# The final layer norm taken into the last two experts of a routed mixture

## The chip, the cores and the metric

One core of a Trainium2 chip. The metric is the device time of one execution in microseconds (us), the median of the runs of a kernel. Below, PE is TensorE, DVE is VectorE, ACT is ScalarE, POOL is GpSimd and SP is SyncE.

## The reference

The kernel computes one layer of a diffusion trunk for 2048 latent tokens of width 1024: a modulation, a windowed attention with a layer norm, and then a mixture of 16 experts with a residual sum and a second layer norm. The part that matters here, shortened:

```python
def expert_choice_ffn(t, router, w1, w3, w2):
    cap = 2 * n // N_EXPERTS                       # 256 tokens for each expert
    aff = softmax(t @ router)
    gate, idx = lax.top_k(swapaxes(aff, 1, 2), cap)
    xg = t[idx]
    hid = silu(xg @ w1[e]) * (xg @ w3[e])          # inner width 2048
    y = (hid @ w2[e]) * gate
    return zeros.at[idx].add(y)                    # a token can be in several experts
# x <- LN(alpha * x + gate2 * moe(modulate(x)));   LN over the 1024 columns, then * ln2_g + ln2_b
```

A token's row can be normalised only after every expert that chose it has added to it.

## The kernel before

Up to 1339 us of the profile, modulation, projection and attention run. Attention leaves in DRAM the modulated tokens with their affinities (`tok_scr`) and the residual rows (`res_scr`, 2048 x 1024). `choice` then searches the 256th best affinity of each expert while the first weights load.

`experts` goes over the 16 experts. `run` writes expert 0 and expert 15 out and loops over the others. The weights of an expert are 12 pieces of 2 MB (`ExpertWeights.load`, L1099, on SP's queue, three buffers, each load after VectorE has read the buffer); each piece is two half pieces, so that an expert has 24 steps `u`. In each step ScalarE rounds a half piece to `w_hi` and VectorE subtracts it to get `w_lo` (L1107), both for half piece u + 3 and both once TensorE has used half piece u (a ring of three buffers); TensorE multiplies half piece u in three products per block (L1563). Steps 0 to 15 make the inner values in the accumulators A and B, steps 16 to 19 the first 512 output columns in A, and 20 to 23 the last 512 in B. Each engine has one written-out order of work per step: activation, transposes, the weighing of the output (`weigh`, L1434) and so on stand before the conversion of their step.

POOL gathers the 256 rows of an expert in two indirect transfers (L1375), a row block of 128 each. The weighted rows `y` go to `res_scr` with two indirect accumulating transfers (L1391), the next expert's only after these have landed. Columns 0 to 511 of `y` are written in step 20, columns 512 to 1023 at step 0 of the next expert; behind the last expert by `weigh(LAST, 1)` (L1486).

`final_norm` (L1571) is a block of its own behind a barrier. It loads all 2048 rows in four groups of four tiles (a tile is 128 rows), takes moments on VectorE (L1661 to L1667), the power -1/2 on POOL (L1636), normalises on ScalarE (L1643), multiplies by the gain on VectorE (L1654), adds the bias on POOL (L1630), and SP stores each tile (L1617).

Of the kernel before, what the change touches and what calls it, by code (L numbers as in the profile page):

```python
# [19 lines left out]
F32 = mybir.dt.float32  # L20
F32R = mybir.dt.float32r
# [1101 lines left out]
def choice(nc, d, io, scratch, const, stream, aff, slot_of, tables):  # L1123
# [11 lines left out]
    with ExitStack() as ctx:  # L1135
# [23 lines left out]
        made, same_made, aff_turned, aff_moved = sem("made4"), sem("same_made"), sem("aff_turned"), sem("aff_moved")  # L1159
        branched, counted, summed, judged = sem("branched"), sem("counted"), sem("summed4"), sem("judged")  # L1160
        widened, best_turned, best_done = sem("widened"), sem("best_turned"), sem("best_done")
        masks_done, count_done, above_summed, missing_done = sem("masks_done"), sem("count_done"), sem("above_summed"), sem("missing_done")
        ranked, early_done, chosen_done, placed, slots_mid, slots_done = (sem("ranked"), sem("early_done"), sem("chosen_done"),
                                                                          sem("placed"), sem("slots_mid"), sem("slots_done"))
# [7 lines left out]
        def _(sp):  # L1172
# [3 lines left out]
            sp.wait_ge(row_loaded, 16)  # L1176
# [10 lines left out]
        def _(pool):  # L1187
            pool.memset(ones[:], 1.0).then_inc(made, 1)
# [9 lines left out]
        def _(dve):  # L1198
# [6 lines left out]
            dve.wait_ge(aff_turned, 1)  # L1205
# [20 lines left out]
            dve.tensor_copy(best_wide[:], option[NB % 2][:, 3:4].broadcast_to([P, P])).then_inc(widened, 1)  # L1226
            dve.wait_ge(best_turned, 1)
            dve.tensor_copy(best[:], ps_a[:, 0:d.E]).then_inc(best_done, 1)
            dve.wait_ge(best_done, 1)
# [3 lines left out]
            with nc.allow_low_precision(reason="counts up to 16 are exact"):  # L1233
                dve.tensor_reduce(count[:], above[:].rearrange("p t e -> p e t"), AX_X, ALU.add).then_inc(count_done, 1)
            dve.wait_ge(above_summed, 1)
            dve.tensor_scalar(missing[:], ps_n[0][:, 0:d.E], -1.0, float(d.CAP), ALU.mult, ALU.add).then_inc(missing_done, 1)
            dve.wait_ge(missing_done, 1)
            dve.wait_ge(ranked, 1)
            dve.tensor_tensor(early[:], ps_r[:, 0:NE].rearrange("p (t e) -> p t e", e=d.E), over_tiles(missing[:]),
                              ALU.is_le).then_inc(early_done, 1)  # L1240
            dve.wait_ge(early_done, 1)
            dve.tensor_tensor(early[:], early[:], equal[:], ALU.mult).then_inc(early_done, 1)
            dve.wait_ge(early_done, 2)
            dve.tensor_tensor(chosen[:], early[:], above[:], ALU.add).then_inc(chosen_done, 1)
            dve.wait_ge(placed, 1)
            dve.tensor_tensor(slot_of[:], ps_r[:, 0:NE].rearrange("p (t e) -> p t e", e=d.E), chosen[:],
                              ALU.mult).then_inc(slots_mid, 1)
            dve.wait_ge(slots_mid, 1)
# [3 lines left out]
        def _(pe):  # L1252
# [11 lines left out]
            last.then_inc(aff_turned, 1)  # L1264
# [22 lines left out]
def experts(nc, d, io, scratch, const, stream, slot_of, tables):  # L1287
# [10 lines left out]
    with ExitStack() as ctx:  # L1298
# [466 lines left out]
```

## Time and profile before

| | us |
|---|---|
| median of 3 runs | 3738.34 |
| lowest, highest | 3737.51, 3739.59 |
| the profiled execution's own time | 3738.6 |
| its span, first to last instruction | 3736.9 |
| TensorE busy in it | 3451.0 |
| VectorE, ScalarE, POOL busy | 2050.6, 1497.7, 784.0 |

The span is what the trace covers; what lies around it is 1.7 us. A busy share says only how much of the span an engine has an instruction in work; which engine sets the time of a stretch is read from that stretch.

### The profile page before, as it was taken

How to read it: one execution, taken by the hardware profiler on the slowest of the kernel's cores; microseconds unless marked ns; L12 is line 12 of the kernel's file. 1: busy time of each engine (PE TensorE's matmuls, PEld its weight loads, DVE VectorE, ACT ScalarE, POOL GpSimd, SP SyncE). 2: the span in 40 equal slices, each digit the busy share in tenths (PEclk: the TensorE clock that was granted, in tenths of full speed). 3: DMA queues.
4: the chain of work that ended last, by engine and by line, in shares of the span. 5: the costliest groups of instructions: out<-in, count | busy, mean ns of one | idle time of the engine just before them, and what ended most of it. 6: DMA issues, size and time to landing. Idle time of an engine off the chain costs nothing. (4 is left out here: it accounts for less than half of the span.)

```text
span 3736.9 us, 49071 instructions
## 1 busy us (share of the span) xinstructions
PE 3451.0 (92%) x17312; PEld 2752.4 (74%) x17312; DVE 2050.6 (55%) x2332; ACT 1497.7 (40%) x1834; POOL 784.0 (21%) x590
## 2 busy tenths in 40 slices
PE   4999779999999839999999999999999999999990
PEld 1888657777777628888888888888888888888870
DVE  2555466666666545555555555555555555555546
ACT  1223255555555414344344344333333333333331
POOL 2343125555555520000000000000000000000005
PEclk8999889999999959999999999999999999999995
DMA  7345532333333234656656656656656656656525
GB/s 243 125 160 172 180 91 88 102 97 98 92 101 98 72 124 169 203 180 202 203 180 204 203 180 205 203 180 204 203 180 204 203 180 204 203 180 204 195 98 196
DMA packets 339617, 617.37 MB, mean 165 GB/s; under 512 B 17988, under 2 KB 104036, under 8 KB 337508
## 3 DMA queue, kind: packets, MB, share of 16 engines
q1 hardware_dynamic: 313448, 569.69, 44.9%
q0 software_dynamic: 9216, 33.82, 4.1%
q10 hardware_dynamic: 16896, 13.11, 1.2%
q8 instruction: 34, 0.56, 0.1%
q14 instruction: 23, 0.19, 0.0%
HBM read 543.54 MB, written 73.04 MB: 165 GB/s over the span
## 5 line engine op out<-in xcount | busy, mean ns | idle before, releaser
L1118 DVE TENSOR_TENSOR w_lo<-raw,w_hi 128x2048 fp32r<-128x2048 f32 x384 | 880.1, 2292 | 1048.2 <-ACT w_hi L1115 1048.2
L1115 ACT ACTIVATE w_hi<-raw 128x2048 fp32r<-128x2048 f32 x384 | 735.5, 1915 | 1349.7 <-PE ps_a L1563 715.5
L1391 POOL DMA_INDIRECT res_scr<-y,index_out x32 | 73.0, 2282 | 1846.9 <-DVE y L1440 1726.8
L1563 PE MATMUL ps_b<-w_hi,xt_hi 128*128 128x512 f32 x1024 | 408.4, 399 | 0.0
L1563 PE MATMUL ps_a<-w_hi,xt_hi 128*128 128x512 f32 x1024 | 405.8, 396 | 0.0
L1563 PE MATMUL ps_a<-w_lo,xt_hi 128*128 128x512 f32 x1024 | 404.5, 395 | 0.0
L1563 PE MATMUL ps_b<-w_lo,xt_hi 128*128 128x512 f32 x1024 | 404.4, 395 | 0.0
L1563 PE MATMUL ps_a<-w_hi,xt_lo 128*128 128x512 f32 x1024 | 404.4, 395 | 0.0
L1563 PE MATMUL ps_b<-w_hi,xt_lo 128*128 128x512 f32 x1024 | 404.2, 395 | 0.0
L886 DVE TENSOR_TENSOR pt_lo<-ps_pt,pt_hi 128x512 fp32r<-128x512 f32 x320 | 219.3, 689 | 154.0 <-ACT pt_hi L788 152.1
L872 DVE TENSOR_REDUCE neg_max<-ps_s 128x1 f32<-128x641 f32 x256 | 209.9, 820 | 118.3 <-PE ps_s L980 118.1
L788 ACT ACTIVATE pt_hi<-ps_pt 128x512 fp32r<-128x512 f32 x320 | 191.0, 598 | 208.1 <-PE ps_pt L990 204.4
L740 POOL TENSOR_SCALAR prob<-prob,inv 128x641 f32<-128x641 f32 x256 | 201.2, 806 | 345.6 <-DVE inv L879 345.6
L780 ACT ACTIVATE prob<-ps_s,neg_max 128x641 f32<-128x641 f32 x256 | 203.2, 794 | 139.8 <-DVE neg_max L872 139.8
L1563 PEld LDWEIGHTS ps_a<-w_hi,xt_lo 128*128 128x128 f32 x1024 | 191.9, 187 | 47.0
L1563 PEld LDWEIGHTS ps_b<-w_hi,xt_lo 128*128 128x128 f32 x1024 | 191.9, 187 | 46.8
L1563 PEld LDWEIGHTS ps_a<-w_hi,xt_hi 128*128 128x128 f32 x1024 | 191.9, 187 | 46.4 <-DVE xt_lo L1356 0.2
L1563 PEld LDWEIGHTS ps_a<-w_lo,xt_hi 128*128 128x128 f32 x1024 | 192.0, 188 | 46.2
L1563 PEld LDWEIGHTS ps_b<-w_hi,xt_hi 128*128 128x128 f32 x1024 | 192.1, 188 | 44.8
L1563 PEld LDWEIGHTS ps_b<-w_lo,xt_hi 128*128 128x128 f32 x1024 | 192.2, 188 | 44.5
L1563 PE MATMUL ps_a<-w_hi,ht_hi 128*128 128x512 f32 x512 | 202.0, 394 | 0.0
L1563 PE MATMUL ps_b<-w_hi,ht_hi 128*128 128x512 f32 x512 | 200.5, 392 | 0.0
(220 smaller groups left out, 6305.2 us busy)
## 6 DMA issues: line engine op xcount, KB each, us to landing
raw<-in_moe_w SPq DMA_DIRECT2D x192, 2048.0 KB, 8.0
k_in<-kt_scr SPq DMA_DIRECT2D x64, 384.0 KB, 4.2
ada_raw<-in_ada_w SPq DMA_DIRECT2D x16, 1024.0 KB
qt_scr<-qt_out SPq DMA_DIRECT2D x16, 1024.0 KB, 4.6
q_in<-qt_scr SPq DMA_DIRECT2D x64, 256.0 KB, 3.6
v_in<-v_scr SPq DMA_DIRECT2D x64, 192.0 KB, 3.7
ada_raw<-in_ada_w SPq DMA_DIRECT2D x4, 2048.0 KB, 17.4
x_in<-in_x SPq DMA_DIRECT2D x16, 512.0 KB, 5.7
```

Source lines behind the costliest of these rows:

```text
L740: last = pool.tensor_scalar(prob[pg][:, h, :], prob[pg][:, h, :], inv[pg][:, h:h + 1], 1.0, ALU.mult, ALU.mult)
L780: act.activation(prob[g][:, h, :], ps_s[h % 2][:, W0:C1 + 1], ACT.Exp, bias=neg_max[g % 2][:, h:h + 1], accum_out=total[g][:, h:h + 1]).th ...
L788: act.activation(pt_hi[b][:], ps_t[b][:], ACT.Copy).then_inc(pt_hi_done, 1)
L872: dve.tensor_reduce(neg_max[g % 2][:, h:h + 1], ps_s[h % 2][:, W0:C1 + 1], AX_X, ALU.max, negate=True).then_inc(maxed, 1)
L886: dve.tensor_tensor(pt_lo[b][:], ps_t[b][:], pt_hi[b][:].bitcast(F32), ALU.subtract).then_inc(pt_lo_done, 1)
L1115: eng.activation(self.w_hi[b][:], src, ACT.Copy).then_inc(self.w_hi_done, 1)
L1118: eng.tensor_tensor(self.w_lo[b][:], src, self.w_hi[b][:].bitcast(F32), ALU.subtract).then_inc(self.w_lo_done, 1)
L1391: pool.indirect_dma_start(scratch["res"], bass.IndirectOffsetOnAxis(ap=index_out[s][:], axis=0), y[:, s, :], None, compute_op=ALU.add).the ...
L1563: last = pe.matmul(acc[:, s, :], x[:, k0 + k, rows], w[b][:, k, :], start=(first and k == 0 and i == 0), stop=(stop and k == KH - 1 and i ...
```

## The change

`final_norm` is gone. Its work is done in `experts`, in 18 tiles: 0 to 15 are the rows in order, 16 and 17 (`near`) are the 256 rows that expert 14 chose. Experts 0 and now also 14 and 15 are written out, 1 to 13 loop. Tiles 0 to 8 are taken in expert 14, at its steps 6, 8, ..., 22, from `res_scr` without expert 14's sums; tiles 9 to 15 in expert 15 at steps 4, 6, ..., 16, after expert 14's scatter; tiles 16 and 17 at its steps 18 and 20. Expert 14's scatter waits until tiles 0 to 8 are loaded and finished by POOL. The rows of expert 14 are gathered by index after tile 15, normalised like a tile and stored over the earlier rows by index. The rows of expert 15 aren't scattered to `res_scr` any more: the rest of each row is gathered, added to `y`, normalised in place, and stored by index after the near rows are in.

For a tile, VectorE takes moments after its conversion of the step, POOL makes scale and shift, ScalarE normalises one step later after its own conversion, and POOL multiplies by the gain and adds the bias. SP's load of a tile, and the store of the tile three earlier, stand between its weight loads. Four tile buffers are used, two of them in the place of `one_hot`. `minus_half` and the two rows of gain and bias are made in `choice`; several semaphores there are merged. In the last step of expert 15 TensorE finishes row block 0 before row block 1.

The diff, cut:

```diff
@@ choice
+            for row, src in (("row_g", "ln2_g"), ("row_b", "ln2_b")):
+                sp.dma_start(tables[row][:], io[src].broadcast_to([P, d.D])).then_inc(row_loaded, 16)
+            pool.memset(tables["minus_half"][:], -0.5)
...
@@ experts
+    RT = 4
+    NN = d.NT + NS
+    NEARLY = NN // 2
+    TILE_AT = {6 + 2 * t if t < NEARLY else SUBS + 4 + 2 * (t - NEARLY): t for t in range(NN)}
...
             body(0, True)
-            with eng.Fori(1, LAST) as e:
+            with eng.Fori(1, LAST - 1) as e:
                 body(e, True)
+            body(LAST - 1, True)
             body(LAST, False)
+        def tile_at(e, u):
+            return TILE_AT.get(SUBS * (e - LAST + 1) + u) if isinstance(e, int) and e >= LAST - 1 else None
...
@@ experts, sync
+            def load_tile(t):
...
+                if t == 0:
+                    sp.wait_ge(indexed, d.E)
+                    sp.wait_ge(scattered, 16 * NS * (LAST - 1))
+                if t == NEARLY:
+                    sp.wait_ge(scattered, 16 * NS * LAST)
+                wait(sp, tile_stored[t % RT], loads_before(t))
+                sp.dma_start(tiles[t % RT], scratch["res"][t * P:(t + 1) * P, :]).then_inc(tile_loaded[t % RT], 16)
+            def store_tile(t):
...
+                sp.wait_ge(affine_done, 2 * t + 2)
+                sp.dma_start(out[0, t * P:(t + 1) * P, :], tiles[t % RT]).then_inc(tile_stored[t % RT], 16)
+            def body(e, more):
                 for n in range(stream.PIECES):
...
+                    for u in (2 * n, 2 * n + 1):
+                        t = tile_at(e, u - 4)
+                        if t is not None:
+                            if t >= RT - 1:
+                                store_tile(t - RT + 1)
+                            load_tile(t)
...
@@ experts, gpsimd
+            def finish_tile(t):
+                pool.wait_ge(var_done, t + 1)
+                pool.tensor_tensor(rstd[:, t:t + 1], var_eps[:, t:t + 1], minus_half[:], ALU.pow).then_inc(scales, 1)
+                pool.wait_ge(scales, 2 * t + 1)
+                pool.tensor_tensor(shift[:, t:t + 1], neg_mean[:, t:t + 1], rstd[:, t:t + 1], ALU.mult).then_inc(scales, 1)
+                pool.wait_ge(norm_done, t + 1)
+                pool.tensor_tensor(tiles[t % RT], tiles[t % RT], row_g[:], ALU.mult).then_inc(affine_done, 1)
+                pool.wait_ge(affine_done, 2 * t + 1)
+                pool.tensor_tensor(tiles[t % RT], tiles[t % RT], row_b[:], ALU.add).then_inc(affine_done, 1)
...
+            def finish_last():
+                pool.wait_ge(gate_done, d.E)
+                for s in range(NS):
+                    pool.indirect_dma_start(xg[:, s, 0:d.D], None, scratch["res"],
+                                            bass.IndirectOffsetOnAxis(ap=index_out[s][:], axis=0)).then_inc(rest_gathered, 16)
+                for t in range(NEARLY, d.NT):
+                    finish_tile(t)
+                    if t >= d.NT - 1:
+                        for s in range(NS):
+                            gather_near(s)
+                for s in range(NS):
+                    finish_tile(d.NT + s)
+                    store_near(s)
+                pool.wait_ge(near_stored, 16 * NS)
+                for s in range(NS):
+                    t = NN + s
+                    pool.wait_ge(var_done, t + 1)
+                    pool.tensor_tensor(rstd[:, t:t + 1], var_eps[:, t:t + 1], minus_half[:], ALU.pow).then_inc(scales, 1)
+                for s in range(NS):
+                    pool.wait_ge(fixed, 2 * s + 2)
+                    pool.indirect_dma_start(out[0], bass.IndirectOffsetOnAxis(ap=index_out[s][:], axis=0),
+                                            y[:, s, :], None).then_inc(fixed_stored, 16)
...
                 pool.wait_ge(index_kept, e + 1)
+                if not more:
+                    finish_last()
+                    return
+                if isinstance(e, int) and e == LAST - 1:
+                    for t in range(NEARLY):
+                        finish_tile(t)
+                    for b in range(RT):
+                        pool.wait_ge(tile_loaded[b], 16 * len(range(b, NEARLY, RT)))
                 pool.wait_ge(y_done, 2 * NS * (e + 1))
...
@@ experts, scalar (after the conversion of the step)
+                    t = tile_at(e, u - 1)
+                    if t is not None:
+                        act.wait_ge(scales, 2 * t + 2)
+                        act.activation(tiles[t % RT], tiles[t % RT], ACT.Identity, scale=rstd[:, t:t + 1],
+                                       bias=shift[:, t:t + 1]).then_inc(norm_done, 1)
...
@@ experts, vector
+            def sum_rows(c, s):
+                cols = slice(c * BANK, (c + 1) * BANK)
+                dve.scalar_tensor_tensor(out=y[:, s, cols], in0=ps["AB"[c]][:, s, :], scalar=gate[:, s:s + 1],
+                                         in1=row_g2[:, cols], op0=ALU.mult, op1=ALU.mult).then_inc(y_done, 1)
+                dve.wait_ge(y_done, 2 * NS * LAST + NS * c + s + 1)
+                dve.tensor_tensor(y[:, s, cols], y[:, s, cols], xg[:, s, cols], ALU.add).then_inc(rest_added, 1)
...
                     if u == Y0:
                         dve.wait_ge(gate_done, e + 1)
-                        weigh(e, 0)
+                        if more:
+                            weigh(e, 0)
+                        else:
...
+                            dve.wait_ge(rest_gathered, 16 * NS)
+                            for s in range(NS):
+                                sum_rows(0, s)
+                            for s in range(NS):
+                                dve.wait_ge(rest_added, s + 1)
+                                last = dve.bn_stats(stats[:, 2 + s, 0, :], y[:, s, 0:BANK])
...
+                    t = tile_at(e, u)
+                    if t is not None:
+                        take_tile(t)
             run(dve, body)
-            weigh(LAST, 1)
+            for s in range(NS):
+                t = NN + s
+                dve.wait_ge(half_rows, s + 1)
+                sum_rows(1, s)
+                dve.wait_ge(rest_added, NS + s + 1)
+                take_moments(t, 2 + s, [(1, y[:, s, BANK:2 * BANK])])
+                dve.wait_ge(var_done, t + 1)
+                dve.scalar_tensor_tensor(out=y[:, s, :], in0=y[:, s, :], scalar=neg_mean[:, t:t + 1], in1=row_g[:],
+                                         op0=ALU.add, op1=ALU.mult).then_inc(fixed, 1)
+                dve.wait_ge(fixed, 2 * s + 1)
+                dve.wait_ge(scales, 2 * NN + s + 1)
+                dve.scalar_tensor_tensor(out=y[:, s, :], in0=y[:, s, :], scalar=rstd[:, t:t + 1], in1=row_b[:],
+                                         op0=ALU.mult, op1=ALU.add).then_inc(fixed, 1)
...
@@ trunk
-        final_norm(nc, d, io, scratch, const, out)
```

`take_tile` waits for the tile's load (for a near tile, for its gather) and calls `take_moments`: two `bn_stats` of 512 columns, `bn_aggr`, and two one-column operations for the negated mean and the variance with epsilon. `store_near` waits for `affine_done` of its tile and for all sixteen tile stores.

## Rows read from the trace of the kernel before

**Rows 1.** The page, part 1: busy time of each engine, share, instructions.
```profile
PE 3451.0 (92%) x17312; PEld 2752.4 (74%) x17312; DVE 2050.6 (55%) x2332; ACT 1497.7 (40%) x1834; POOL 784.0 (21%) x590
```
**Rows 2.** Busy time by stretch: us, then busy us, granted clock, DMA share, GB/s.
```profile
3365.10:3505.00 139.90, 139.72 (x658) 113.76 (x657) 73.94 (x48) 55.69 (x41) 7.88 (x7) 1.00 0.58 195
3504.90:3637.60 132.70, 130.41 (x581) 105.75 (x579) 60.20 (x37) 46.97 (x33) 5.95 (x4) 1.00 0.41 135
3637.60:3652.00 14.40, 0.00 (x0) 0.00 (x0) 0.00 (x0) 0.00 (x0) 3.13 (x2) 0.60 0.43 73
3652.00:3737.00 85.00, 0.00 (x0) 0.00 (x0) 64.38 (x76) 18.54 (x16) 52.29 (x21) 0.50 0.54 210
```
**Rows 3.** The timeline behind the last matmul: start, us, engine, line, operation.
```profile
3635.44 1.41 DVE L1440 SCALAR_TENSOR_TENSOR y<-ps_b,gate,row_g 128x512 f32<-128x512 f32 x2 [12.01 <-PE ps_b L1563]
3652.03 0.39 SPq L1606 DMA_DIRECT2D r_in<-res_scr  x1
```
**Rows 4.** The end of the experts' block (L1298) on POOL, by line; durations in ns.
```profile
L1298 POOLq DRAIN  x1: 5299/5299/5299, 3646.5 to 3646.5; - x1
```
**Rows 5.** The timeline of ScalarE and VectorE in the last two experts.
```profile
3573.03 1.92 ACT L1115 ACTIVATE w_hi<-raw 128x2048 fp32r<-128x2048 f32 x1 [3.69 <-PE ps_a L1563]
3578.63 1.91 ACT L1115 ACTIVATE w_hi<-raw 128x2048 fp32r<-128x2048 f32 x1 [3.68 <-PE ps_a L1563]
3602.80 1.92 ACT L1115 ACTIVATE w_hi<-raw 128x2048 fp32r<-128x2048 f32 x1 [3.78 <-PE ps_a L1563]
3608.24 1.92 ACT L1115 ACTIVATE w_hi<-raw 128x2048 fp32r<-128x2048 f32 x1 [3.52 <-PE ps_a L1563]
...
3494.99 2.29 DVE L1118 TENSOR_TENSOR w_lo<-raw,w_hi 128x2048 fp32r<-128x2048 f32 x1 [3.06 <-ACT w_hi L1115]
3517.31 2.29 DVE L1118 TENSOR_TENSOR w_lo<-raw,w_hi 128x2048 fp32r<-128x2048 f32 x1 [3.31 <-ACT w_hi L1115]
3598.15 2.30 DVE L1118 TENSOR_TENSOR w_lo<-raw,w_hi 128x2048 fp32r<-128x2048 f32 x1 [2.01 <-ACT w_hi L1115]
3610.26 2.29 DVE L1118 TENSOR_TENSOR w_lo<-raw,w_hi 128x2048 fp32r<-128x2048 f32 x1 [3.15 <-ACT w_hi L1115]
```
**Rows 6.** Norm operations by line (least/median/most ns) and by group (busy us, mean ns).
```profile
L1654 DVE TENSOR_TENSOR r_in<-r_in,row_g x16: 1210/2496/3362, 3673.7 to 3725.8; 128x1024 f32 x16
L1630 POOL TENSOR_TENSOR r_in<-r_in,row_b x16: 2333/3238/3321, 3675.1 to 3731.3; 128x1024 f32 x16
L1675 DVE COPY scale<-rstd x4: 170/2299/2299, 3666.8 to 3715.8; 128x4 f32<-128x4 f32 x4
L731 POOL TENSOR_TENSOR rstd<-var_eps,minus_half x16: 558/566/585, 575.8 to 1318.7; 128x1 f32<-128x1 f32 x16
...
L1661 DVE BATCH_NORM_STATS2 stats<-r_in 128x6 f32<-128x512 f32 x32 | 19.4, 676 | 24.5 <-DMA r_in<-res_scr 24.5
L1643 ACT ACTIVATE r_in<-r_in,shift,scale x16 | 18.5, 1229 | 83.5 <-DVE shift L1677 83.5
L1665 DVE BATCH_NORM_AGGREGATE mean_var<-stats 128x2 f32<-128x12 f32 x16 | 1.6, 163 | 0.0
L1667 DVE TENSOR_SCALAR var_eps<-mean_var 128x4 f32<-128x4 f32 x4 | 0.7, 170 | 0.1
```
**Rows 7.** The weight loads (KB, us to landing), and the norm's first loads by stretch.
```profile
raw<-in_moe_w SPq DMA_DIRECT2D x192, 2048.0 KB, 8.0
...
3653.50:3660.00 6.50, 0.00 (x0) 0.00 (x0) 0.00 (x0) 0.00 (x0) 0.00 (x0) 0.50 0.99 379
```
**Rows 8.** Expert 14's scatter on POOL's timeline, and all scatters' landing.
```profile
3504.91 1.62 POOL L1391 DMA_INDIRECT res_scr<-y,index_out  x1 [114.92 <-DVE y L1440]
3518.46 1.31 POOL L1383 COPY index_out<-index 128x1 uint32<-128x1 uint32 x2 [8.61 <-DMA res_scr<-y,index_out]
...
DMA to landing us min/median/max: 6.1/6.8/11.7
```
**Rows 9.** The gathers of an expert's rows (L1375): issue to landing.
```profile
DMA to landing us min/median/max: 4.3/5.1/8.0
```

More of the change, by code:

```diff
@@ L1310, in experts @@
         y = sb("y", [P, NS, d.D])
-        one_hot = sb("one_hot", [P, d.NT, d.CAP], F16)
+        spare = sb("spare", [P, 2, d.D])
+        one_hot = spare[:].bitcast(F16).rearrange("p a (b c) -> p (a b) c", c=d.CAP)
+        tiles = [spare[:, b, :] for b in range(2)] + [sb(f"tile{b}", [P, d.D])[:] for b in range(2, RT)]
+        row_g, row_b, minus_half = tables["row_g"], tables["row_b"], tables["minus_half"]
+        stats = sb("stats6", [P, 4, 2, 6])
+        mean_var = sb("mean_var6", [P, NN + NS, 2])
+        var_eps = sb("var_eps6", [P, NN + NS])
+        neg_mean = sb("neg_mean6", [P, NN + NS])
+        rstd = sb("rstd6", [P, NN + NS])
+        shift = sb("shift6", [P, NN])
+        index_near = [sb(f"index_near{s}", [P, 1], U32) for s in range(NS)]
         slots, token, row_g2 = tables["slots"], tables["token"], tables["row_g2"]
@@ new lines, in gather_near, with store_near @@
+            def gather_near(s):
+                t = d.NT + s
+                pool.wait_ge(tile_stored[t % RT], loads_before(t))
+                pool.indirect_dma_start(tiles[t % RT], None, scratch["res"],
+                                        bass.IndirectOffsetOnAxis(ap=index_near[s][:], axis=0)).then_inc(near_loaded[s], 16)
+            def store_near(s):
+                t = d.NT + s
+                pool.wait_ge(affine_done, 2 * t + 2)
+                for b in range(RT):
+                    pool.wait_ge(tile_stored[b], 16 * len(range(b, d.NT, RT)))
+                pool.indirect_dma_start(out[0], bass.IndirectOffsetOnAxis(ap=index_near[s][:], axis=0),
+                                        tiles[t % RT], None).then_inc(near_stored, 16)
@@ L1387, in body @@
                 pool.wait_ge(index_kept, e + 1)
+                if not more:
+                    finish_last()
+                    return
+                if isinstance(e, int) and e == LAST - 1:
+                    for t in range(NEARLY):
+                        finish_tile(t)
+                    for b in range(RT):
+                        pool.wait_ge(tile_loaded[b], 16 * len(range(b, NEARLY, RT)))
                 pool.wait_ge(y_done, 2 * NS * (e + 1))
@@ L1558, in body @@
                     pe.wait_ge(w_lo_done, n + 1)
-                    for k in range(KH):
-                        for s in range(NS):
+                    order = [(k, s) for k in range(KH) for s in range(NS)]
+                    if not more and u == SUBS - 1:
+                        order = [(k, s) for s in range(NS) for k in range(KH)]
+                    for k, s in order:
                             rows = slice(s * P, (s + 1) * P)
```

225 lines of the change are left out of this document (86 added, 139 removed).

## Prediction

> **What bounds the kernel now.** I read the page's totals first, then the stretches of the end, then its timeline. TensorE is busy 92% of the span and the granted clock in the experts is 1.00 [rows 1, 2]. By stretches [rows 2], an inner expert takes 139.9 us with TensorE busy 139.72; the last one 132.7 (130.41 busy, until the multiply waiting for it starts at 3635.44 [rows 3]). While experts run nothing but TensorE sets the time. After 3635.44 comes a tail of 101.5 us (span 3736.9) without TensorE: the last scatter and its end, 3635.4 to 3652.0, and the final layer norm, 3652.0 to 3736.9 [rows 2, 3]. So the change can win at most the tail less what must follow the last matmul, and pays with every microsecond for which it starves TensorE in the last two experts.
>
> **What goes.** All 85 us of the norm's own block go, and its barrier: 5.3 us of POOL drain behind the last scatter [rows 4]. The last scatter's two accumulating transfers become two gathers of 1 to 3 us of POOL early in the last expert, an addition on VectorE and two plain stores. The last weight piece multiplies its 24 products in another order, at no cost: row block 0 is complete 2.7 us (half of 5.44) before the end.
>
> **The spread work, tiles 0 to 15.** Each tile is due every second step, 11.2 us (ScalarE's conversions, which start when TensorE lets a buffer go, stand 5.60 apart in the first 16 steps, 5.44 in the last 8 [rows 5]). Per tile: VectorE 2 x 0.68 + 0.16 + two small operations of 0.17 and hand-overs = 2.05 us; ScalarE 1.23; POOL 0.57 for the power, the one-column product between 0.17 (a small one on VectorE) and 0.57 (I take 0.3), and two 128x1024 products at 2.34 alone, up to 3.32 beside VectorE = 5.6 to 7.5 [rows 6]. None fills 11.2. The engines' shares leave room: VectorE 73.94 and ScalarE 55.69 of 139.9, POOL 7.79 [rows 2]. ScalarE loads no table for the same Identity form in the norm of before [rows 6]: its line has no load beside it, and none is charged.
>
> VectorE and POOL block one another: VectorE's 128x1024 product took 1.21 alone and 3.36 beside POOL, and a 4-column copy 2.30 instead of 0.17 [rows 6]. So a weight conversion (2.29) can start up to 2.34 later. Cover: it is finished 4.25 us after TensorE let go of a buffer (1.92 ScalarE, 2.29 VectorE [rows 5]), and TensorE needs it two steps (11.2) after; 6.95 us are free, against 2.34 + 2.05 = 4.4. Cost on TensorE: 0, and without that cover 18 x 4.4 = 79 us. The Trainium skill, GPSIMD Engine Reference, section 1 Specifications, says that GpSimd's SBUF interfaces are shared with VectorE and contend with its instructions that have two SBUF inputs, not only with its two-port modes; these rows agree. By its Advanced Engine Details, section VectorE Performance Modes, it is the two-port instructions that GpSimd blocks; if it were these alone, the blocks of the end below would go and the forecast would be some 7 us lower, on rival B's side; VectorE's 3.36 is that of a product with two inputs and speaks against it.
>
> DMA: 2 MB of weights land in 8.0 us of every 11.2; a large load alone moves 379 GB/s [rows 7], so 0.5 MB in and 0.5 MB out are about 1.4 us each and fit. Tile loads and stores stand in SP's queue between weight loads. SP now waits there for the product of tile t-3 (about 1 to 3 us late) and, at tile 9, for expert 14's scatter. That scatter is POOL's, behind nine tiles: tile 8 is taken behind the conversion of 3494.99 [rows 5], which POOL's addition for tile 7 pushes to 3496.8, so moments at 3501.1, scales 3502, ScalarE 3503.3, two products 3508.2. The scatter then starts 3.3 us later than the 3504.91 of before, and two scatters take 13.6 us until POOL sees them [rows 8]: 3521.8. Weight piece 5 of the last expert, due after the conversion of 3517.31 [rows 5], at 3519.6, goes out 2.2 us late and is first used five steps (28 us) after. Cost 0. Expert 14 leaves the loop and is written out; experts 14 and 15 step alike in the trace of before though only 15 is outside it [rows 2, 5], cost 0. The renamed semaphores and two row loads of 0.5 MB in the choice stage lie beside 45 us of search: 0 (bound +-2).
>
> **The end, where it costs.** Times on the clock of before. Tile 15 is taken in step 16. VectorE's conversion there starts 3598.15 [rows 5], plus 1.65 wait for POOL (tile 14's addition) and 2.3: 3602.1; moments 2.05: 3604.1; power and shift 0.9 and hand-over: 3605.1; ScalarE 1.23: 3606.3; POOL waits for the conversion of step 17 until 3607.5; two products 4.7: 3612.3. Only then does POOL issue the gather of expert 14's rows. A gather lands 4.3 to 8.0 us after issue, median 5.1 [rows 9]: 3616.7 to 3620.4; I take 3619, as two are issued in a row. VectorE, in order, has waited for it since step 18's conversion (3610.26 + 2.0 + 2.3 = 3614.6), and all its later work stands behind: 4.4 us.
> Then moments to 3621.1 and conversion 22 to 3623.4, under TensorE's need of it, 3635.4 - 2 x 5.44 = 3624.5. Step 20 now holds, ahead of conversion 23, the first half of the last rows: 2 x 0.70 (weigh), 2 x 0.65 (add the gathered rest: a 512-column form not in the trace, between half of 1.21 and half of 3.36 = 1.68), 2 x 0.68 statistics = 4.1, and the additions wait for POOL's two products of tile 16: about 3.1. So 3630.6, conversion 23 at 3632.9, needed 3630.0: **TensorE loses 2.9**, ends at 3638.3.
> Tile 17: moments to 3635.0, scales 3636, ScalarE 3637.1, POOL mult 3639.5; VectorE's long product of row block 0 gets in between (1.2): 3640.9; addition 3643.3; second indirect store issued 3643.4, landing 6.1 to 11.7, median 6.8 for the accumulating form [rows 8], the only row for a plain one: 3650.2. POOL waits for that before it makes block 0's scale (0.57): 3650.9. VectorE: second product 1.2 (3652.2); then block 1, which stands behind it in order: 0.70 + 0.65 + 0.68 + 0.16 + 0.34 + 0.5 hand-overs = 3.0 (3655.2); power 3655.9 beside the first product (3656.5), second product 3657.8. POOL issues the last store: 1.6 (3659.4). It is in memory 6.8 after issue, 3664.7. POOL's drain took 5.3 us after a landed scatter [rows 4]: either it overlaps the landing (3665) or follows it (3670). Middle: 3667.4, span shorter by 69.5.
> Against the profiled execution's own 3738.6: 3669.1; its 3738.6 is 0.3 above the median 3738.34, so **3669**.
>
> **Rivals.**
> B, the second pass over expert 14's rows is hidden: the gather lands by 3616, no TensorE loss, near rows stored before they are wanted. Then 3635.4 + 3.0 (block 1) + 0.6 + 1.2 + 1.2 (products, power beside) + 1.6 issue = 3642.4 (with hand-overs), landing or drain 5.2 to 10.5: 3647.6 to 3653; time about 3652. For: gathers of 4.3 exist. Against: the chain of tile 15 leaves POOL no earlier issue.
> C, the gather or the stores cost more: it takes as long as a scatter is seen to (13.6 for two [rows 8]): lands 3626, VectorE is stuck 11 us, conversion 22 late by 6, all behind it moves: +7 to +12, about 3679. For: both gathers share POOL with products; against: SP issues its last weight load at step 14, so that only tile stores are left beside them.
> D, the slower side: VectorE's queue becomes the bound of experts 14 and 15. Mechanism: each tile's POOL products and moments delay conversions past the 6.95 us of cover. Price: full 4.68 + 2.05 = 6.7 us per tile, 18 x 6.7 = 121, less the 69.5 won: +51, 3790. It decides from 3.9 us of TensorE lost per tile. Against: VectorE idles 66 of 139.9 us [rows 2]; a 4.4 us delay is under the cover.
> E, it doesn't take the norm off the tail: POOL falls behind its 11.2 us pace, tiles remain when TensorE ends. Four left at 7.5 us each: +30, 3699. It needs over 11.2 a tile where the dearest rows give 7.5.
>
> **Chances.** Forecast 0.60 (own range 3660 to 3679), B 0.13, C 0.18, E 0.05, D 0.04. The range 3652 to 3688 leaves out D, E and the ends of B and C. A measurement of this kernel can tell about 0.2% (7 us) from no change: faster 0.95, within 0.01, slower 0.04.
>
> **What would show it.** Expert 14 stays at 139.9 with TensorE busy throughout. In step 18 of the last expert the waits show VectorE's statistics on the near gather for 3 to 6 us. TensorE pauses once, before piece 23, for 1 to 5 us. In the chain that ended last: near store, power, VectorE's products of both blocks, last store, drain. The last matmul ends near 3638 and the span near 3667. No pause before piece 23 makes B right; a pause in expert 14 or in steps 5 to 17 makes D's start; loads of tile 9 landing after step 4 would break the SP step.

## The result, and the profile after

The changed kernel takes 3644.78 us (median of 4 runs, 3643.91 to 3646.57) against 3738.94 (4 runs, 3737.51 to 3739.59) for the kernel before beside it: a ratio of 0.9749 [0.9735, 0.9763], 94 us faster. The forecast was 3669 with a range of 3652 to 3688. The sign and the bulk of the gain were foreseen; the time lies 24 us under the forecast and 7 under the range.

The profiled execution took 3644.52 us, with a span of 3642.8. Its total of each engine, to be read against [rows 1]:

```profile
PE 3433.2 (94%) x17312; PEld 2755.1 (76%) x17312; DVE 2050.1 (56%) x2364; ACT 1499.9 (41%) x1836; POOL 867.1 (24%) x652
```

TensorE runs the same 17312 matmuls in 17.8 us less. The norm's change gives it no reason to. Three stretches of after, an inner expert, experts 14 and 15 together, and what stands behind the last matmul (columns as in [rows 2]):

```profile
2946.00:3086.00 140.00, 139.98 (x671) 115.08 (x668) 74.05 (x49) 56.88 (x41) 7.22 (x6) 1.00 0.59 199
3344.59:3620.74 276.15, 270.17 (x1239) 221.36 (x1237) 188.25 (x180) 123.69 (x91) 154.68 (x88) 0.99 0.69 235
3620.80:3642.80 22.00, 0.00 (x0) 0.00 (x0) 10.34 (x15) 0.00 (x0) 8.18 (x7) 0.60 0.17 72
```

In 140 us of an inner expert, far from any edit, 671 matmuls are recorded, where 140 us of before hold 659. Such counts are rough; the period, from one expert's gate to the next, is the measure: 139.77 us before and 138.45 after, as the mean of the 13 that follow expert 1's gate. In experts 14 and 15 TensorE is idle for 276.15 - 270.17 = 6.0 us. The tail is 22 us where [rows 2, 3] had 101.5.

The times that divide the span are VectorE's copy of the gate, one in each expert, and the last matmul. Before they are:

```profile
1405.11 0.16 DVE L1463 COPY gate<-xg 128x2 f32<-128x2 f32 x1
3364.43 0.17 DVE L1463 COPY gate<-xg 128x2 f32 x1
3635.02 0.39 PE L1563 MATMUL ps_b<-w_hi,ht_lo 128*128 128x512 f32 x1
```

and after:

```profile
1403.55 0.16 DVE L1623 COPY gate<-xg 128x2 f32<-128x2 f32 x1
3344.59 0.17 DVE L1623 COPY gate<-xg 128x2 f32<-128x2 f32 x1
3620.34 0.40 PE L1750 MATMUL ps_b<-w_hi,ht_lo 128*128 128x512 f32 x1
```

Expert 0's gate comes 1.6 us earlier (over all runs the start of that stage lay in a band of some 6 us, so no cause is given). From there to expert 14's gate the 14 periods take 1941.0 where they took 1959.3: 18.3 us gained in experts that the diff leaves alone. From expert 14's gate to the last matmul, 276.2 against 271.0: 5.2 lost. So TensorE ends 14.7 us earlier, at 3620.7, where a later end (3638.3) was forecast.

Each step of an expert multiplies 24 products out of one weight buffer, and the spacing of ScalarE's conversions (L1115), which TensorE paces, is a step. Before: 5.60 in steps 0 to 15, 5.44 in steps 16 to 23 [rows 5]. After, two conversions paced by steps of the first kind and two by steps of the second, in expert 13:

```profile
3130.17 1.92 ACT L1115 ACTIVATE w_hi<-raw 128x2048 fp32r<-128x2048 f32 x1 [3.52 <-PE ps_b L1750]
3135.61 1.92 ACT L1115 ACTIVATE w_hi<-raw 128x2048 fp32r<-128x2048 f32 x1 [3.52 <-PE ps_a L1750]
...
3165.17 1.92 ACT L1115 ACTIVATE w_hi<-raw 128x2048 fp32r<-128x2048 f32 x1 [3.83 <-PE ps_a L1750]
3170.77 1.92 ACT L1115 ACTIVATE w_hi<-raw 128x2048 fp32r<-128x2048 f32 x1 [3.68 <-PE ps_a L1750]
```

The two have changed places: 16 steps now take 5.44, and 8 take 5.60. That is 8 x 0.16 = 1.3 us an expert.

The waits of experts 14 and 15 that matter (who waited for whom: us in total, times, longest):

```profile
ACT spare L1546 <- POOL shift L1449: 35.3, 7, 8.3
ACT tile L1546 <- POOL shift L1449: 17.4, 4, 5.6
...
PE ps_et L1691 <- DVE hid L1631: 4.8, 2, 2.4
DVE stats L1578 <- DMA spare<-res_scr,index_near: 4.3, 1, 4.3
...
PE ps_b L1750 <- DVE w_lo L1118: 1.2, 1, 1.2
```

The forecast had the last two (4.4 on the near gather, and a pause ahead of piece 23). It had neither ScalarE's 52.7 us behind POOL's `shift`, nor TensorE's two waits for `hid`. The first of these two can be followed in the timeline. VectorE and POOL:

```profile
3420.68 2.81 DVE L1118 TENSOR_TENSOR w_lo<-raw,w_hi 128x2048 fp32r<-128x2048 f32 x1
...
3429.24 3.34 DVE L1118 TENSOR_TENSOR w_lo<-raw,w_hi 128x2048 fp32r<-128x2048 f32 x1 [1.07 <-ACT w_hi L1115]
...
3434.18 2.28 DVE L1118 TENSOR_TENSOR w_lo<-raw,w_hi 128x2048 fp32r<-128x2048 f32 x1
3436.38 1.22 DVE L1631 TENSOR_TENSOR hid<-ps_b,act_out 128x1024 f32<-128x1024 f32 x1
```

```profile
3417.01 4.34 POOL L1453 TENSOR_TENSOR tile<-tile,row_b 128x1024 f32<-128x1024 f32 x1
3421.31 2.60 POOL L1447 TENSOR_TENSOR rstd<-var_eps,minus_half 128x1 f32<-128x1 f32 x1
3423.98 0.19 POOL L1449 TENSOR_TENSOR shift<-neg_mean,rstd 128x1 f32<-128x1 f32 x1
3425.53 2.42 POOL L1451 TENSOR_TENSOR tile<-tile,row_g 128x1024 f32<-128x1024 f32 x1 [1.35 <-ACT tile L1546]
```

and ScalarE, then TensorE:

```profile
3424.21 1.24 ACT L1546 ACTIVATE tile<-tile,shift,rstd 128x1024 f32<-128x1024 f32 x1 [4.39 <-POOL shift L1449]
3425.35 1.01 ACT L1534 ACTIVATE act_out<-ps_a 128x1024 f32<-128x1024 f32 x1
3426.26 1.07 ACT L1389 ACTIVATE ht_hi<-ps_et 128x512 fp32r<-128x512 f32 x2
3427.21 1.93 ACT L1115 ACTIVATE w_hi<-raw 128x2048 fp32r<-128x2048 f32 x1
...
3437.66 0.90 PE L1691 MATMUL ps_et<-ident,hid 128*128 128x128 f32 x3 [2.39 <-DVE hid L1631]
```

Read in order of cause. POOL's addition for one tile runs 4.34 beside VectorE. The next tile's one-column power, 0.56 alone [rows 6], falls into VectorE's conversion of 3420.68 and lasts 2.60, until just behind that conversion's end. ScalarE's pass waits 4.39 for `shift`, and ScalarE's queue stands behind it: the activation, the fills of the hidden layer and the weight conversion of 3427.21 follow one on another with no wait of their own. So VectorE's conversion starts at 3429.24 and, beside POOL's products, takes 3.34 for 2.29; the tile's moments and one more conversion go before `hid`, and TensorE stands for 2.39. At the end of that pause the granted clock falls:

```profile
3437.00:3439.60 2.60, 1.94 (x9) 1.95 (x10) 0.60 (x1) 2.42 (x2) 1.25 (x2) 0.59 0.99 284
3439.60:3441.00 1.40, 1.40 (x5) 1.10 (x4) 0.68 (x1) 1.40 (x3) 1.32 (x2) 0.54 1.04 388
```

Both stretches mix the two levels: from 3437.6 to 3440 it is 0.50 of 2.4 GHz, the lower level of 1.2, and from 3441 on 1.00 again. The other wait for `hid`, at 3579.05, was as long (2.43) and shows 1.00 behind it. Nor does the fall come with the first pause in every run: in e7_after_tail below that pause is 2.46 and the clock stays at 1.00.

The tail, what sets its end:

```profile
3624.14 1.72 POOL L1468 DMA_INDIRECT out_x<-spare,index_near  x1 [0.30 <-POOL spare L1453]
3628.26 0.57 POOL L1489 TENSOR_TENSOR rstd<-var_eps,minus_half 128x1 f32<-128x1 f32 x1 [2.41 <-DMA out_x<-spare,index_near]
3628.94 1.28 DVE L1670 SCALAR_TENSOR_TENSOR y<-y,rstd,row_b 128x1024 f32<-128x1024 f32 x1 [4.01 <-POOL rstd L1489]
...
3635.77 0.97 POOL L1492 DMA_INDIRECT out_x<-y,index_out  x1 [0.72 <-DVE y L1670]
```

```profile
L1308 POOLq DRAIN  x1: 6997/6997/6997, 3635.5 to 3635.5; - x1
L1308 SPq COMPARE_BRANCH  x1: 38/38/38, 3639.1 to 3639.1; - x1
```

POOL sees the near store 4.1 us after its issue. SP, which waits for the last stores, goes on at 3639.1, 3.3 after the last issue (3635.77), but POOL's drain ends at 3642.5. The drain follows the landing by some 3.4 us.

### The profile page after: what moved, and what is told of

It is laid out like the page before. It is cut to its first block, busy times and chain, and to the rows that moved or that the text cites. A ratio compares the mean times of both kernels' runs of the same rounds, so it can differ in the third digit from the quotient of the medians.

```text
span 3642.8 us, 48743 instructions
## 1 busy us (share of the span) xinstructions
PE 3433.2 (94%) x17312; PEld 2755.1 (76%) x17312; DVE 2050.1 (56%) x2364; ACT 1499.9 (41%) x1836; POOL 867.1 (24%) x652
## 4 chain that ended last, share of the span: by engine, by line
PE 57%; DVE 2%; POOL 1%; ACT 1%; issue 1%; DMA 0%; POOLq 0%; DVEq 0%; ACTq 0%
PE ps_a L1750 27%; PE ps_b L1750 27%; PE ps_et L1691 2%; DVE w_lo L1118 1%; POOL rstd L1447 0%; ACT w_hi L1115 0%; PE ps_i L1681 0%; DVE stats L1578 0%; DMA xg<-tok_scr,index 0%; POOL tile L1453 0%; DMA spare<-res_scr,index_near 0%; POOL tile L1451 0%; POOL spare L1451 0%; POOL spare L1453 0%; DVE y L1601 0%
## 5 line engine op out<-in xcount | busy, mean ns | idle before, releaser
L1118 DVE TENSOR_TENSOR w_lo<-raw,w_hi 128x2048 fp32r<-128x2048 f32 x384 | 896.7, 2335 | 971.1 <-ACT w_hi L1115 971.1
L1115 ACT ACTIVATE w_hi<-raw 128x2048 fp32r<-128x2048 f32 x384 | 735.6, 1916 | 1275.3 <-PE ps_a L1750 676.6
L780 ACT ACTIVATE prob<-ps_s,neg_max 128x641 f32<-128x641 f32 x256 | 203.2, 794 | 139.9 <-DVE neg_max L872 139.8
```

Source lines behind the costliest of these rows:

```text
L780: act.activation(prob[g][:, h, :], ps_s[h % 2][:, W0:C1 + 1], ACT.Exp, bias=neg_max[g % 2][:, h:h + 1], accum_out=total[g][:, h:h + 1]).th ...
L1115: eng.activation(self.w_hi[b][:], src, ACT.Copy).then_inc(self.w_hi_done, 1)
L1118: eng.tensor_tensor(self.w_lo[b][:], src, self.w_hi[b][:].bitcast(F32), ALU.subtract).then_inc(self.w_lo_done, 1)
```

## The experiments

Two questions: what made the inner experts faster, and where TensorE and the tail differ from the forecast. A 32-byte tensor `gap` ahead of another shifts the start of every tensor after it; nothing reads it. A period is the time from one expert's gate to the next, averaged over inner experts. The starts in the partition, modulo 256 bytes, from each program's allocation (the two weight buffers, the transposed input `xt`, the hidden layer `ht`), with the steps measured:

| kernel | weights | xt | ht | steps 0 to 15 | steps 16 to 23 |
|---|---|---|---|---|---|
| before | 224 | 192 | 224 | 5.60 | 5.44 |
| after | 224 | 224 | 0 | 5.44 | 5.60 |
| e1_before_xt32 | 224 | 224 | 0 | 5.44 | 5.60 |
| e2_before_w0 | 0 | 0 | 32 | 5.44 | 5.60 |
| e3_after_oldplace | 224 | 0 | 32 | 5.60 | 5.60 |
| e4_after_all32 | 224 | 224 | 32 | 5.44 | 5.60 |
| e5_after_ht96 | 224 | 224 | 96 | 5.44 | 5.60 |
| e6_after_ht224 | 224 | 224 | 224 | 5.44 | 5.44 |

**Before, with `xt` moved by 32 bytes.** The kernel before, with nothing of the norm changed:

```diff
+        gap_a = sb("gap_a", [P, 8])
         (ahead of xt_hi)
```

> The kernel before with one unused 32-byte tile put in front of xt_hi, nothing else. xt_hi and xt_lo then start at 32 modulo 64 bytes of a partition, as in the changed kernel, and ht_hi and ht_lo at 0 modulo 64, as there; before it was the other way round; w_hi and w_lo stay at 32. Theory P (placement): a product whose stationary tile starts at 0 modulo 64 costs 5.60 us per step of 24 and one at 32 costs 5.44. So steps 0 to 15 fall from 5.60 to 5.44, steps 16 to 23 rise from 5.44 to 5.60, an expert falls from 139.8 to 138.5, and the time is 3738.9 - 16 x 1.28 = 3718. Rival Q (the faster inner experts come from the rewritten order, the shorter loop or the merged semaphores): the time stays 3739 and the steps keep 5.60 and 5.44.

Measured: 3717.15 us, ratio 0.9941 [0.9924, 0.9957]. 21.5 us go with one unused tensor, as theory P expected (3718), and an inner period is 138.38. So the change holds two effects, the placement (3738.6 to 3717.2) and the norm (3717.2 to 3644.8, 72.4).

**Before, with the weights moved too.**

```diff
+        gap_w = sb("gap_w", [P, 8])
         (ahead of w_hi)
+        gap_a = sb("gap_a", [P, 8])
         (ahead of xt_hi)
```

> The kernel before with 32 unused bytes in front of w_hi and 32 in front of xt_hi: w_hi and w_lo now start at 0 modulo 64, xt at 0, ht at 32. Theory P1 (only the stationary operand's place counts): steps 0 to 15 stay at 5.60, steps 16 to 23 at 5.44, time 3739. Rival P2 (what counts is that stationary and moving operand have the same place modulo 64): steps 0 to 15 fall to 5.44, steps 16 to 23 rise to 5.60, time 3718. Rival P3 (the moving operand's place counts too, each at 0 costs): all steps 5.60 or more, time 3759 or more.

Measured: 3717.12 (2 runs), 0.9941 [0.9922, 0.9961]. Theory P1 (3739) fell and rival P2 held. All three start elsewhere, the steps are those of e1: it is the place of `xt` and `ht` relative to the weights that counts, not a start of its own.

**After, with `xt` and `ht` moved by 32 bytes.**

```diff
+        gap_a = sb("gap_a", [P, 8])
         (ahead of xt_hi)
```

> The changed kernel with 32 unused bytes in front of xt_hi: xt starts at 0 and ht at 32 modulo 64, as in the kernel before. Theory P: an inner expert takes 139.8 again, all 16 lose 1.28, the time is 3644.8 + 20.5 = 3665, which is what the spread norm is worth alone: 74 us against the kernel before. The steps of the last two experts have 0.16 more cover, so TensorE's lost time there may fall by up to 2 us. Rival Q: 3645.

Measured: 3680.0, 0.9839 [0.9822, 0.9855]; 3665 was expected. The 16 steps of `xt` became slow as forecast, but the 8 of `ht`, now at 32, stayed slow. All 24 at 5.60:

```profile
3140.92 1.92 ACT L1115 ACTIVATE w_hi<-raw 128x2048 fp32r<-128x2048 f32 x1 [3.69 <-PE ps_b L1751]
3146.52 1.92 ACT L1115 ACTIVATE w_hi<-raw 128x2048 fp32r<-128x2048 f32 x1 [3.69 <-PE ps_a L1751]
...
3164.19 1.92 ACT L1115 ACTIVATE w_hi<-raw 128x2048 fp32r<-128x2048 f32 x1 [3.69 <-PE ps_b L1751]
3169.79 1.92 ACT L1115 ACTIVATE w_hi<-raw 128x2048 fp32r<-128x2048 f32 x1 [3.69 <-PE ps_a L1751]
```

So both rules modulo 64 fell, the one of the expectation (the place of one operand) and P2 of the run before (starts equal modulo 64): 32 and 224 are equal by it and slow.

**After, with `ht` alone moved by 32 bytes.**

```diff
+        gap_b = sb("gap_b", [P, 8])
         (ahead of ht_hi)
```

> The changed kernel with 32 unused bytes in front of ht_hi: xt and ht both start at 32 modulo 64. Theory P: steps 16 to 23 fall from 5.60 to 5.44, 1.28 an expert, 20.5 in all, less what the last two experts can't take (they are held up by POOL and ScalarE as it is, up to 2.6): 3624 to 3627. Rival Q: 3645.

Measured: 3647.87, 0.9756 [0.974, 0.9772]: no gain, the same miss by the same rule.

**After, with `ht` moved by 96 and by 224 bytes.** These tell 128 from 256:

```diff
+        gap_b = sb("gap_b", [P, 24])      (e6: [P, 56])
```

> The changed kernel with 96 unused bytes in front of ht_hi: ht_hi and ht_lo start at 96 modulo 256, w_hi and w_lo at 224, xt at 224. The steps of the runs so far fit one rule: 5.44 us where stationary and moving operand start at the same place, 5.60 where not, but not whether the place is taken modulo 128 or 256. Theory P128: 96 and 224 are the same modulo 128, steps 16 to 23 fall from 5.60 to 5.44, time about 3645 - 20.5 + up to 3 = 3625 to 3628. Rival P256: steps stay at 5.60, 3645.

> The changed kernel with 224 unused bytes in front of ht_hi: ht starts at 224 modulo 256 as xt, w_hi and w_lo do. P128 and P256 both: all 24 steps of the inner experts at 5.44, 1.28 us less an expert, 3625 to 3628 (the last two experts are held up by POOL, ScalarE and VectorE and may not take their share of 2.6). Rival, place is not what counts: 3645.

Measured: 3640.59 (2 runs), 0.9737 [0.9719, 0.9755], steps of `ht` still 5.60, as rival P256 had it. Its 4 us against after are not in the steps of `ht`: 2.1 are there at expert 14's gate, and 1.9 come behind it (274.3 against 276.2), where TensorE has the same waits (4.7 and 1.0) but the granted clock stays at 1.00 and TensorE is busy for 268.5 us instead of 270.2. And 3631.58, 0.9712 [0.9697, 0.9727], 13 us less than after, with `ht` at 5.44:

```profile
3169.40 1.92 ACT L1115 ACTIVATE w_hi<-raw 128x2048 fp32r<-128x2048 f32 x1 [3.44 <-PE ps_a L1751]
3174.84 1.91 ACT L1115 ACTIVATE w_hi<-raw 128x2048 fp32r<-128x2048 f32 x1 [3.53 <-PE ps_b L1751]
```

```profile
3335.18 0.17 DVE L1624 COPY gate<-xg 128x2 f32<-128x2 f32 x1
3611.08 0.39 PE L1751 MATMUL ps_b<-w_hi,ht_lo 128*128 128x512 f32 x1
```

Its period is 137.43, 1.0 us under after's and not the expected 1.28. The expected 3625 to 3628 was missed by 4: from expert 0's gate (1408.48) the 14 periods take 1926.7, 14.3 us less than after's where 14 x 1.28 = 17.9 were expected, and the last two experts (276.3 against 276.2) gave nothing. There TensorE idled 6.9 us instead of 6.0, and the granted clock fell twice. Expert 0's gate came 4.9 us later than in after; that explains why the profiled execution (3635.78) was the slowest of the four, but not the median. All eight kernels fit one rule: 24 products take 5.44 us when the two operands start at the same place modulo 256 bytes, and 5.60 in the others, which are 32, 64, 128 or 224 bytes apart modulo 256. It is not modulo 512: in the kernel before, `w_hi` starts at 80864 and `ht_hi` at 168672, 256 apart modulo 512, and its steps take 5.44. Why is open; no run here looks inside.

**The order of the tail.** POOL makes both scales ahead of its wait for the near stores; VectorE does both blocks' first product ahead of their second (cut):

```diff
-                pool.wait_ge(near_stored, 16 * NS)
                 for s in range(NS):
                     t = NN + s
                     ...
+                pool.wait_ge(near_stored, 16 * NS)
...
-                dve.wait_ge(fixed, 2 * s + 1)
+            for s in range(NS):
+                t = NN + s
+                dve.wait_ge(fixed, s + 1)
```

> The changed kernel with the end in another order: POOL makes the scales of both last row blocks before it waits for the near rows' store, and VectorE takes the moments and the first product of both blocks before the second product of either. Theory T (the end waits for the near store, and block 1's work stands behind it): in the changed kernel the near store is in 3628.2, the last store is issued 3635.8. Without block 1 behind it the last store can be issued at 3628.3 + 1.4 + 0.3 = 3630.0, 5.8 us earlier: 3639. Rival: the order of VectorE's work doesn't matter because the end of the last stores and POOL's drain do: 3645, at most 1 us less.

Measured: 3642.59 (5 runs), 0.9742 [0.9729, 0.9756]: 2.2 less, 5.8 expected. 2.2 is little beside the spread of the runs (3640.62 to 3643.99, after 3643.91 to 3646.57); the tail shows the effect better, and fell from 22.1 to 18.8. The stores then wait for VectorE:

```profile
3629.02 2.47 DVE L1672 SCALAR_TENSOR_TENSOR y<-y,rstd,row_b 128x1024 f32<-128x1024 f32 x2
3631.08 1.29 POOL L1492 DMA_INDIRECT out_x<-y,index_out  x1 [2.70 <-DVE y L1672]
```

The wait for the near store was real, but behind it stood VectorE's own sequence for both blocks, which now sets the issue of the last store, 11.7 us behind the last matmul instead of 15.0.

**POOL's products nearly gone.** They take 8 of the 1024 columns; gain and bias of the others are left out:

```diff
-                pool.tensor_tensor(tiles[t % RT], tiles[t % RT], row_g[:], ALU.mult)
+                pool.tensor_tensor(tiles[t % RT][:, 0:8], tiles[t % RT][:, 0:8], row_g[:, 0:8], ALU.mult)
```

and the same for `row_b`.

> The changed kernel in which POOL multiplies and adds only 8 of the 1024 columns of each tile, so gain and bias are left out for the rest of the columns of tiles 0 to 17. Theory L (TensorE's lost time in the last two experts comes from POOL: its two long products delay its power of the next tile and VectorE's conversions, ScalarE waits for the scale with the activation behind it): TensorE loses nothing in expert 14, which takes 138.5 instead of about 141.0, and about 3 us less in expert 15, and the near rows' gather and stores come about 5 us earlier: 3645 - 2.5 - 3 - 5 = 3634 or a little more. Rival M (moments on VectorE in front of its conversions, or the tile's ScalarE pass, cost the time): TensorE's loss stays, only the end gains: 3640.

Measured: 3632.44, 0.9713 [0.9698, 0.9728]. Experts 14 and 15 from the gate to the last matmul, in e1 (no spread norm at all), and in this kernel:

```profile
3346.04:3614.18 268.14, 268.11 (x1239) 220.13 (x1237) 132.91 (x84) 103.07 (x73) 13.04 (x10) 1.00 0.51 169
```

```profile
3349.63:3617.94 268.31, 268.31 (x1239) 220.09 (x1238) 167.67 (x185) 123.52 (x91) 57.28 (x90) 1.00 0.71 243
```

After's row above has 276.15 and 270.17. The same 1239 matmuls: without POOL's products TensorE loses 0.2 us, with them 8.0 us, 6.0 of it idle and 2.1 in busy time, where the clock fell. Gathers, loads, stores, moments, scales and ScalarE's pass are all still there, so POOL's 128x1024 products are what TensorE pays for. The small operations tell how. By shape, in the last two experts, after:

```profile
L1447 POOL TENSOR_TENSOR rstd<-var_eps,minus_half 128x1 f32<-128x1 f32 x18 | 28.1, 1561 | 64.1 <-DVE var_eps L1584 64.1
...
L1118 DVE TENSOR_TENSOR w_lo<-raw,w_hi 128x2048 fp32r<-128x2048 f32 x46 | 122.1, 2655 | 70.2 <-ACT w_hi L1115 70.2
```

and here:

```profile
L1118 DVE TENSOR_TENSOR w_lo<-raw,w_hi 128x2048 fp32r<-128x2048 f32 x50 | 114.6, 2292 | 105.3 <-ACT w_hi L1115 105.3
...
L1447 POOL TENSOR_TENSOR rstd<-var_eps,minus_half 128x1 f32<-128x1 f32 x18 | 10.0, 554 | 136.8 <-DVE var_eps L1584 136.8
```

Without the products conversions keep their 2.29 and VectorE is idle when the power runs, so all 18 take 0.55; with them VectorE is behind, starts a conversion as soon as it has a tile's variance, and the mean power takes 1.56. The tail is 15.7 us: the near store goes out at 3611.18, before the last matmul. In spans that is 7.8 us in the last two experts and 6.4 in the tail, less a start of expert 0 that was 5.3 later.

**Gain and bias on VectorE.** It computes the tile with two operations of two inputs; POOL keeps the power, and ScalarE's pass and `shift` go (cut):

```diff
-                pool.tensor_tensor(tiles[t % RT], tiles[t % RT], row_g[:], ALU.mult)
-                pool.tensor_tensor(tiles[t % RT], tiles[t % RT], row_b[:], ALU.add)
+                dve.scalar_tensor_tensor(out=tiles[t % RT], in0=tiles[t % RT], scalar=neg_mean[:, t:t + 1],
+                                         in1=row_g[:], op0=ALU.add, op1=ALU.mult)
+                dve.scalar_tensor_tensor(out=tiles[t % RT], in0=tiles[t % RT], scalar=rstd[:, t:t + 1],
+                                         in1=row_b[:], op0=ALU.mult, op1=ALU.add)
```

> The changed kernel in which VectorE makes gain and bias of the 18 tiles itself, as it does for the last rows: behind the moments (x - mean) * gain, and, when POOL's power is there, * scale + bias, 1.3 us each. POOL keeps one power of 0.57 a tile, ScalarE has no tile pass. Theory L (the 7.9 us that TensorE loses in the last two experts come from POOL's two products a tile, which block VectorE's conversions and hold ScalarE's scale): with VectorE's 4.7 us a tile in one piece, under the 6.95 of cover, TensorE loses 1 us or nothing, and the near rows are gathered about 10 us earlier, so that the near store is in before the end: 3645 - 7 - 5 = 3633. Rival M (any 4.7 us of VectorE in front of a conversion starves TensorE too): VectorE's load grows by 2.6 a tile, TensorE loses as much as before or more: 3642 to 3650.

Measured: 3634.03, 0.972 [0.9705, 0.9735], 10.7 us less than after: 5.6 in the last two experts and 6.5 in the tail, now 15.6, less a start 1.5 later.

```profile
3346.12:3616.65 270.53, 268.43 (x1239) 220.10 (x1238) 212.22 (x221) 103.09 (x73) 32.73 (x36) 1.00 0.71 241
```

VectorE is busier than in after (212 us against 188), yet TensorE loses 2.4 instead of 8.0. So VectorE's load alone does not starve it, and with e8 it is POOL's products beside VectorE that do. By which way the delay reaches TensorE, the long power and ScalarE's queue behind it or VectorE's own longer conversions, is read from the timeline above; no run takes the two apart.

**Without the second pass over expert 14's rows** (tiles 16 and 17 are left out):

```diff
-                        for s in range(NS):
-                            gather_near(s)
-                for s in range(NS):
-                    finish_tile(d.NT + s)
-                    store_near(s)
-                pool.wait_ge(near_stored, 16 * NS)
+                for b in range(RT):
+                    pool.wait_ge(tile_stored[b], 16 * len(range(b, d.NT, RT)))
...
```

The last scales and stores now wait for the stores of tiles 0 to 15 instead of the near stores.

> The changed kernel without its second pass: tiles 16 and 17 (gather of expert 14's rows, norm, indexed store) are left out, so the rows that expert 14 chose keep their first form. Theory N (the pause in front of piece 23 and the wait of 5 us ahead of the last scales are the near pass; the other 5 to 6 us of TensorE's loss come from tiles 0 to 15): TensorE's loss falls from 7.9 to about 5.5, the tail behind the last matmul from 22.2 to 15.7: 3645 - 2.4 - 6.5 = 3636. Rival: the near pass is covered by the drain at the end: 3642 or more.

Measured: 3636.01, 0.9728 [0.9713, 0.9743]. It was in time what was expected, but not in place: TensorE loses 6.8 instead of 8.0, 5.5 expected (gate 3343.47 to last matmul 3618.42), and both waits for `hid` are there (5.0 us). Of the 9.1 us between the spans, 6.8 are in the tail, now 15.3, 1.2 in the last two experts, and 1.1 are there at expert 14's gate already, which is luck. So the near gather and the pause before piece 23 cost TensorE 1.2 us; the forecast put its whole loss of 2.9 there.

**All three put together**: e6's placement, e7's order, e9's gain and bias.

> The three together: ht_hi and ht_lo at 224 modulo 256 (224 unused bytes ahead), the end in the order of the run e7, and gain and bias on VectorE as in e9. If the effects add: placement -13 (e6), order of the end about -1 where the near store is in early, VectorE's tiles -12: 3645 - 26 = 3619. If VectorE's tiles starve TensorE at the shorter steps (cover 6.6 instead of 6.95): 3625 or more.

Measured: 3617.38 (5 runs, 3616.29 to 3618.27), 0.9676 [0.9663, 0.9689]: 27 us less than after. Its expert 0 starts where after's does, so the rows compare directly:

```profile
1403.47 0.16 DVE L1619 COPY gate<-xg 128x2 f32<-128x2 f32 x1
3330.28 0.17 DVE L1619 COPY gate<-xg 128x2 f32<-128x2 f32 x1
3598.33 0.39 PE L1748 MATMUL ps_b<-w_hi,ht_lo 128*128 128x512 f32 x1
```

14.2 us come from 14 periods, 7.7 from the last two experts (268.4 against 276.2), 6.2 from the tail (15.9 against 22.1). Together 28.1, and 0.1 of an earlier start: the difference of the spans (3642.8 and 3614.6). e9 alone has a tail of 15.6, so e7's order adds nothing here: once the near store goes out before the last matmul, there is no wait left for it to shorten.

## Why the prediction was wrong, point by point

In spans the forecast was 3667.4 and the result 3642.8, 24.6 less. It is made up of 17.6 at the last matmul and 7.0 behind it.

1. **"Expert 14 leaves the loop ..., cost 0", and the step before it, that inner experts stay at 139.9: failed, by far the largest.** The experts' code did not change, the starts of their operands did: 18.3 us in 14 periods and, by e1 (268.1 against 271.0), 2.8 in the last two. e1 shows it alone: 21.5 us. The profile of before held the hint, and I read past it: steps of 24 equal products at 5.60 and at 5.44 [rows 5]. I used both as given and did not ask what made them differ, nor what would happen to it when tensors are added. Another 1.6 us is the earlier start, unexplained.
2. **"Cost on TensorE: 0" for tiles 0 to 15: failed, -5.1 us of the difference.** The loss is 8.0, the forecast's 2.9; "TensorE pauses once" failed with it, as it pauses three times, in expert 14 too. What the runs show in its place: POOL's two products a tile cost it (e8: 0.2 lost without them). 2.1 of the 8.0 are in busy time, where the clock fell; e5 and e7, with the same pauses and a clock of 1.00 throughout, have 0.4 and 0.6 there. By the timeline, two terms were wrong. "POOL 0.57 for the power" was 1.56 on average. The rows had what it took: a 4-column copy of VectorE at 2.30 beside POOL [rows 6]. I took from them a delay of VectorE's conversion and none for POOL's power, which comes just as VectorE turns to a conversion. And the cover was counted for VectorE alone (4.4 of 6.95 us), while ScalarE's pass waited up to 8.3 us with its conversions and the fills of the hidden layer behind it. The wait that lost was for `hid` (4.8 of the 6.0 us idle), which stands outside that cover.
3. **The near gather: held in order; its pause was forecast too dear.** Issue to statistics 6.25 us (forecast 6.7), VectorE's wait 4.3 (4.4), the pause before piece 23 1.2 us (forecast 2.9). e10 shows it was cheap.
4. **The tail, forecast 29.1, measured 22.1.** The order of its steps held: near store, power, both products, last stores, drain. Three sizes were off. The near store was issued 3.4 behind the last matmul, not 5.1. It was seen 4.1 later, not 6.8: I took the accumulating scatter's median for a plain store, the only row there was. From last issue to the end 7.0 passed, not 9.6: landing and drain follow one another, as the dearer of my two cases had it, but with 3.3 and some 3.4 instead of 6.8 and 5.3. From the near store seen to the issue of the last one 7.5 us passed, as forecast (7.6).
5. **What goes: held.** The norm's 85 us and its barrier are gone. Scatter 14 was issued at 3494.0, 149.4 us after expert 14's gate, where before had 140.5 (3504.91 less 3364.43) [rows 8]: 8.9 later and not 3.3, as POOL's tiles take longer. It was seen 12.9 us later (forecast 13.6), tile 9's load went out at 3506.75, and the weight load behind it at 3507.14. VectorE had left its buffer at 3501.9, so it was 5.3 us late (forecast 2.2), but no conversion waited for a weight, so the cost of 0 stands.
6. **Rivals.** None was this. B forecast the right side (3652) for another reason, a hidden second pass. D named the right mechanism for step 2, mutual delays of POOL and VectorE, and priced it at 121 us; it was 8. Its sign that the pause comes in expert 14 was seen. The Trainium skill, GPSIMD Engine Reference, section 1 Specifications, says that GpSimd shares its SBUF interfaces with VectorE and that VectorE's instructions with two SBUF inputs contend for them; these runs agree, both ways: conversions at 2.66 instead of 2.29, powers at 1.56 instead of 0.55. B's sum adds up to 3643.0 and not 3642.4, and POOL's 7.79 is 7.88 in [rows 2]; neither bears on the result.

The range missed because it was built from costs of the edits. The cost of 0 on 14 untouched experts came with no bound (its +-2 was for the choice stage), so there was no room for 0.9% of each.

## What to carry to other kernels

When a loop that paces the kernel does equal work at two speeds, find out why before pricing any change, since a new tensor anywhere ahead can switch it; here it pays to pad so that a matmul's two operands start at the same place modulo 256 bytes. Price a small operation on POOL at what VectorE's neighbouring large one lasts, and follow every queue that waits for it, ScalarE's too: two engines that block one another can cost more than one of them doing all the work. A cost of zero far from an edit still has an uncertainty, and it is multiplied by the loop.

## What the runs showed of the hardware that was not expected

- 24 products of 128x128 by 128x512 take 5.44 us when both operands start at the same byte modulo 256 of a partition, and 5.60 when they are 32, 64, 128 or 224 bytes apart modulo 256 (eight kernels). The cause is open.
- POOL's one-column power takes 0.55 us alone and 2.5 to 2.6 beside VectorE's conversion of 128x2048 with two inputs; the same conversion 2.29 alone and up to 3.76 beside POOL's products; POOL's products 2.4 to 4.42.
- At the end of a pause of TensorE of 2.39 us the granted clock fell to 0.50, until about 3441, some 3.5 us in all, and was 1.00 after; a pause of 2.43 in the next expert left it at 1.00. In e7 the same first pause (2.46) left it at 1.00 as well, and in e6 both pauses (2.56) brought it down. So neither the length nor the place of the pause decides it alone; what does was not tried.
- The four plain indirect stores of 128 rows of 4 KB landed 3.3 to 5.1 us after their issue, where the accumulating ones of before took 6.1 to 11.7 [rows 8], and POOL's drain ended some 3.4 us after the last stores had landed.
